# Two hybrid transformer layers: the mixers and the modulation weights put in another order

## The edit

The input projection's units come in another order: those of the recurrence first. Functions `ada_after` and `unit_plan` say which `w_ada` units stand behind which projection unit: sections 1 to 3 in layer 0, sections 4 and 5 in layer 1. A `w_ada` unit is now one block of 128 rows by 2048 columns, where it was 1024 rows by 256 columns, and is used by four matmuls of 512 columns. `middle` puts small TensorE steps (transposes, means, the recurrence's state) between the halves of a projection unit, and VectorE and ScalarE prepare the recurrence during the projection. The recurrence's products are issued in one part, alternating between the halves of the partitions, before the windowed attention's probabilities are transposed; the latent attention's scores, the windowed attention's values and the recurrence's outputs stand between its two softmaxes. Norms, squares and the additions to `xT` go block by block, with the squares on ScalarE. The shared expert's last product comes before the first gather, which uses three banks. The start waits for the vectors and `x` only, and for the rest of the constants later.

```diff
-IN_UNITS = [(C_Q, 256), (C_KV, KVL + ROPE), (C_HQ, 256), (C_ZF, 256), (C_ZB, 256), (C_I, 256),
-            (C_G, 256), (C_FN, 256), (C_SQ, 256), (C_SK, 256)]
+IN_UNITS = [(C_ZF, 256), (C_ZB, 256), (C_HQ, 256), (C_G, 256), (C_I, 256), (C_Q, 256), (C_KV, KVL + ROPE),
+            (C_SK, 256), (C_SQ, 256), (C_FN, 256)]
+J_ZF, J_ZB, J_HQ, J_G, J_I, J_Q, J_KV, J_SK, J_SQ, J_FN = range(10)
...
-OUT_BANK = (5, 0, 1, 2)
...
+OUT_BANK = (2, 3, 4, 1, 6, 0, 2, 3)
+OF_BANK = (2, 3, 4, 1)
+AT_BANK = ((6, 7), (0, 1))
+ADA_BANK = 7
+ADA_IN = ((1, 2, 3), (4, 5))
+ADA_STEP = ((0, 3, 6, 8), (0, 2, 4, 6, 8))
+
+
+def ada_after(l, j):
+
+    turns = len(ADA_STEP[l]) - 1
+    if not 0 <= j < turns * len(ADA_IN[l]):
+        return []
+    k, s = ADA_IN[l][j // turns], j % turns
+    return [(k, b) for b in range(ADA_STEP[l][s], ADA_STEP[l][s + 1])]
...
+        if l == 0:
+            for b in range(ADA):
+                put("ada", 0, b)
+        for j in range(N_IN):
+            put("in", l, j)
+            for k, b in ada_after(l, j):
+                put("ada", k, b)
+        for j in range(N_OUT):
+            put("out", l, j)
+        for j in range(3):
+            put("shared", l, j)
+        at["experts", l] = n
+        n += 6 * NPAIR
+    return at
+
+
+UNIT_AT = unit_plan()
...
+            def ada(k, b):
+                c0 = (k % 3) * UNIT
+                load(UNIT_AT["ada", k, b], w_ada_v[k // 3, :, b:b + 1, c0:c0 + UNIT])
...
-                        ada(U_ADA2 + (k - 1) * PAIR, k)
+                    load(UNIT_AT["in", l, j], w_in_v[l, :, :, c0:c0 + w])
+                    for k, b in ada_after(l, j):
+                        ada(k, b)
...
+            def ada_unit(k, b):
+
+                n = UNIT_AT["ada", k, b]
+                unit_full(pe, n)
+                for c in range(4):
+                    m = mm(ps[32 * c:32 * c + 32, ADA_BANK, :], scond[:, b, :], slot(n)[:, c * 512:(c + 1) * 512],
+                           start=(b == 0), stop=(b == ADA - 1))
+                used(m)
...
+                def middle(j):
+
+                    for k, b in ada_after(l, j - 1):
+                        if b == ADA - 1:
+                            ada_turn(k)
+                    if j == J_I:
...
+                        wait(pe, "flip_copied", l, 1)
+                        for g in range(NG):
+                            m = tr(ps[:, 5, g * T:(g + 1) * T], u2(U_SKV)[:, g, 0:P])
+                        m.then_inc(S["k_turned"][0], 1)
+                        wait(pe, "lat_sq", l, 1)
+                        for b in range(2):
+                            mm(ps[:, 6, 0:TT], C["ones"], cqn[:, b, :], start=(b == 0), stop=(b == 1))
+                        mm(ps[:, 6, TT:2 * TT], C["ones"], rsq[:, 0:TT], start=True, stop=True)\
+                            .then_inc(S["lat_mean"][0], 1)
+                        wait(pe, "recur_ready", l, 1)
+                        for n in range(4):
+                            m = tr(ps[:, 0, n * P:(n + 1) * P], KD[:, n, :])
+                        m.then_inc(S["kd_turned"][0], 1)
+                    if j == J_FN:
+                        wait(pe, "cache_copied", l, 1)
+                        wait(pe, "kd_copied", l, 1)
+                        for n in range(4):
+                            for r in range(2):
+                                h = 2 * (n % 2) + r
+                                m = mm(ps[64 * r:64 * r + 64, 1, n * HD:(n + 1) * HD], KDt[:, n, 64 * r:64 * r + 64],
+                                       Vh[:, n // 2, 0, h * HD:(h + 1) * HD], start=True, stop=True)
+                        m.then_inc(S["st_done"][0], 1)
+                        wait(pe, "lat_rstd", l, 1)
+                        wait(pe, "k_copied", l, 1)
+                        wait(pe, "u_copied", l, J_SQ + 1)
+                        srt = U[:, U_SQ:U_SK + 1, :].rearrange("p i t -> p (i t)").rearrange("p (b t) -> p b t", t=TT)[:, 0:3, T:TT]
+                        mm(ps[:, 6, 0:3 * T], C["swap_s"], srt, start=True, stop=True).then_inc(S["srot_done"][0], 1)
+
+                def feature_major(j, w):
+
+                    bank = into(j)
+                    for h in range(2):
+                        if h == 1:
+                            middle(j)
+                        for b in range(KB):
+                            m = mm(ps[:, bank, h * TT:(h + 1) * TT], w[:, b, h * P:(h + 1) * P], hT[:, b, :],
...
+                    for k, b in ada_after(l, j):
+                        if b == 0:
+                            pe.wait_ge(mod_taken, k)
+                        ada_unit(k, b)
...
+                for j in range(NCK):
+
+                    w = (j + 1) * CK if j < 2 else P
+                    for n in range(8):
+                        for r in range(2):
+                            m = mm(ps[0:w, AT_BANK[r][n // 4], (n % 4) * T + j * CK:(n % 4) * T + (j + 1) * CK],
+                                   Kt[j][64 * r:64 * r + 64, n, 0:w], Qt[64 * r:64 * r + 64, n, j * CK:(j + 1) * CK],
+                                   start=True, stop=True)
+                m.then_inc(S["at_done"][0], 1)
                 transpose_probs(0)
+
+                wait(pe, "at_masked", l, 1)
+                wait(pe, "kr_ready", l, 1)
+                for h in range(MH):
+                    score(ps[:, 0, h * T:(h + 1) * T], qT[:, h, 0:T], kT[:, h, 0, :])
+                    m = score(ps[:, 6 + h // 2, (h % 2) * TT:(h % 2 + 1) * TT], qT[:, h, T:TT],
+                              kT[:, h, 1:3, :].rearrange("p n t -> p (n t)"))
+                m.then_inc(S["scores"][0], 1)
 
                 def swa_v(h, c):
...
-                def within(r):
-                    for n in range(8):
-                        for j in range(NCK):
-
-                            w = (j + 1) * CK if j < 2 else P
-                            m = mm(ps[0:w, 6 - 2 * r + n // 4, (n % 4) * T + j * CK:(n % 4) * T + (j + 1) * CK],
-                                   Kt[64 * r:64 * r + 64, j, n, 0:w], Qt[64 * r:64 * r + 64, n, j * CK:(j + 1) * CK],
-                                   start=True, stop=True)
-                    m.then_inc(S["at_done"][0], 1)
...
                     m.then_inc(S["of_done"][0], 1)
 
+                transpose_probs(1)
+
+                wait(pe, "o_sq", l, 1)
+                mm(B(1), C["mean_h"], Qt[:, 0:4, :].rearrange("p n t -> p (n t)"), start=True, stop=True)\
+                    .then_inc(S["o_mean"][0], 1)
...
+                unit_full(pe, UNIT_AT["out", l, 0])
+                project(0, 0, (4, 5, 6, 7))
+                project(0, 1, (4, 5, 6, 7))
+
+                values(1, lambda h, c: vM[:, (1, 2, 0)[c], h * MV:(h + 1) * MV])
+
                 for j in range(N_OUT):
...
+                    if j == 2:
+                        wait(pe, "p_copied", l, 2)
                     for h in range(2):
+                        if j == 3:
+                            wait(pe, "mix_added", l, h + 1)
                         if j > 0:
-                            project(j, h, others)
-                        m = project(j, h, HG_BLOCKS)
-                    used(m)
-
-                    if j > 0:
-                        wait(pe, "squares2", l, j)
-                        sum_squares(4, j - 1)
-
-
-                if l == 0:
-                    ada_turn(5, 6)
-                wait(pe, "squares2", l, N_OUT)
...
-                def scatter():
+                def scatter(last=False):
 
                     for b in range(KB):
                         for part in (y_hi, y_lo):
                             m = mm(ps[:, b // 2, (b % 2) * TT:(b % 2 + 1) * TT], part[:, b * P:(b + 1) * P], slotT[:],
                                    start=False, stop=False, skip_group_check=True)
-                    m.then_inc(S["scattered"][0], 1)
+                        if last and b % 2:
+                            m.then_inc(S["sums_done"][0], 1)
...
-                    gather(0, i, l * FILLS + i)
-                    if i == 0:
-                        wait(pe, "shid", l, 1)
-                        unit_full(pe, l, U_SH + 2)
-                    for b in (2 * i, 2 * i + 1):
-                        for f in range(2):
-                            m = mm(ps[:, b // 2, (b % 2) * TT:(b % 2 + 1) * TT], w[:, f, b * P:(b + 1) * P],
-                                   hid[:, f * TT:(f + 1) * TT], start=(f == 0 and b % 2 == 0), stop=False,
-                                   skip_group_check=True)
-                used(m)
+                    gather(0, i, l * FILLS + max(i - 2, 0), (4, 5, 6, 4)[i])
...
-                wait(act, "vec_turned", l, 1)
-                copy(lvec[:], ps[:, 0, 0:VROWS], "vec_stored")
+                def square(b, name):
+                    fn(xn[:, b], xT[:, b], ACT.Square).then_inc(S[name][0], 1)
...
+
                 def norm_mod(k):
...
-                                                    lvec[:, R_N1:R_N1 + 8].unsqueeze(2).broadcast_to([P, KB, NG]),
```

(157 more changed lines are left out.)

797 lines of the change are left out of this document (325 added, 472 removed).

## What the kernel has to compute

```python
def trunk_layer(x, cvec, P, l, lb, ropes, cache):
    m = (jnp.einsum('bd,dk->bk', jax.nn.silu(cvec), P['w_ada'][l]) + P['b_ada'][l])[:, None, :]
    sh1, sc1, g1, sh2, sc2, g2 = jnp.split(m, 6, axis=-1)
    h = rmsnorm(x, P['norm1_g'][l]) * (1 + sc1) + sh1
    u = jnp.einsum('btd,dk->btk', h, P['w_in'][l])
    u_mla, u_hg, u_fn, u_swa = jnp.split(u, IN_SPLITS, axis=-1)
    ...
    mix = jnp.einsum('btk,kd->btd', jnp.concatenate([o_mla, o_hg, o_fn, o_swa], axis=-1), P['w_out'][l])
    x = x + g1 * mix
    h = rmsnorm(x, P['norm2_g'][l]) * (1 + sc2) + sh2
    x = x + g2 * moe_ffn(h, ...)
```

## Baseline

| | |
|---|---|
| time, median of 3 runs | 1634.75 us (1629.21 to 1634.9) |
| the profiled execution: its own time, its span | 1633.62 us, 1631.8 us |
| TensorE matmuls busy in the span | 1480.4 us (91%) |
| VectorE, ScalarE busy | 417.1 us, 309.4 us |
| mean granted clock | 0.952 |
| read from HBM | 499.49 MB |
| TensorE busy, 940 to 970 us (layer 1, after its projection) | 20.28 us of 30 |
| TensorE busy and granted clock, 970 to 1000 us | 25.13 us of 30, 0.61 |
| TensorE's waits for `w_ada` units, in all | 33.3 us, 6 times |
| TensorE's first matmul of layer 1's input projection | 865.52 us |

### One profiled run, no edit

How to read it: one execution, slowest core, us unless ns; L and a number is a source line. 1 busy time by engine, 2 the same in 40 slices (tenths; PEclk the granted TensorE clock), 3 DMA queues, 4 the chain that set the end, 5 groups by cost and what they waited for, 6 DMA issues and landing times.

```text
span 1631.8 us, 25771 instructions
## 1 busy us (share of the span) xinstructions
PE 1480.4 (91%) x10585; PEld 1051.8 (64%) x10585; DVE 417.1 (26%) x785; ACT 309.4 (19%) x551; POOL 43.0 (3%) x79
## 2 busy tenths in 40 slices
PE   3899878899999979999977969899999988999995
PEld 2686556676666646666656858676666656666663
DVE  1114301522222212222231161342222221222223
ACT  1133310211111101111112252211111110111111
POOL 3000000300000000000000000000000000000000
PEclk8899879999999999999999986999999999999997
DMA  9747899379999969999992400229999996999990
GB/s 315 243 148 235 268 329 334 109 308 412 422 422 421 409 254 389 420 421 421 421 320 86 147 32 4 103 95 389 418 422 422 420 406 243 410 423 421 417 403 26
DMA packets 146934, 502.03 MB, mean 308 GB/s; under 512 B 8764, under 2 KB 95040, under 8 KB 97600
## 3 DMA queue, kind: packets, MB, share of 16 engines
q1 hardware_dynamic: 144352, 496.38, 77.9%
q0 software_dynamic: 2528, 4.88, 1.0%
HBM read 499.49 MB, written 1.74 MB: 307 GB/s over the span
## 4 chain that ended last, share of the span: by engine, by line
PE 86%; SPq 4%; DVE 3%; DMA 3%; ACT 2%; issue 1%; POOL 0%; DVEq 0%; ACTq 0%
PE ps L1080 27%; PE ps L1107 14%; PE ps L1003 9%; PE ps L1010 8%; PE ps L658 4%; SPq L432 4%; PE ps L908 3%; PE ps L563 3%; DMA ring<-in_w_ada 3%; PE ps L665 3%; PE ps L608 2%; PE ps L842 2%; PE ps L978 2%; PE ps L1044 1%; PE ps L1061 1%
## 5 line engine op out<-in xcount | busy, mean ns | idle before, releaser
L1080 PE MATMUL ps<-ring,hslots 128*64 128x256 f32 x4096 | 453.1, 379 | 7.8 <-issue 5.9
L1080 PEld LDWEIGHTS ps<-ring,hslots 128*64 128x64 f32 x4096 | 297.4, 137 | 178.2 <-issue 43.1
L1107 PE MATMUL ps<-ring,hidT 128*64 128x512 f32 x1024 | 233.8, 598 | 0.0
L1003 PE MATMUL ps<-sel,h_hi 128*128 128x256 f32 x544 | 149.0, 307 | 3.8 <-DVE hslots L1683 3.8
L1107 PEld LDWEIGHTS ps<-ring,hidT 128*64 128x64 f32 x1024 | 67.8, 136 | 118.2 <-issue 109.6
L1003 PE MATMUL ps<-sel,h_lo 128*128 128x256 f32 x544 | 135.5, 282 | 0.0
L1010 PE MATMUL ps<-slotT,y_hi 128*128 128x256 f32 x528 | 130.0, 284 | 5.3 <-DVE y_lo L1722 5.3
L1010 PE MATMUL ps<-slotT,y_lo 128*128 128x256 f32 x528 | 130.0, 284 | 0.0
L1722 DVE SCALAR_TENSOR_TENSOR y_lo<-ps,gslot,y_hi 128x1024 fp32r<-128x1024 f32 x64 | 82.2, 1284 | 177.4 <-ACT y_hi L1359 177.4
L1003 PEld LDWEIGHTS ps<-sel,h_hi 128*128 128x128 f32 x544 | 103.1, 189 | 29.4 <-issue 24.6
L1706 DVE TENSOR_TENSOR hid<-ps,silu_g 128x256 f32<-128x256 f32 x64 | 27.2, 425 | 342.2 <-ACT silu_g L1348 342.2
(11 more groups left out here) (324 smaller groups left out, 1351.2 us busy)
## 6 DMA issues: line engine op xcount, KB each, us to landing
ring<-in_moe_w_gate SPq DMA_DIRECT2D x128, 1024.0 KB, 8.2
ring<-in_moe_w_up SPq DMA_DIRECT2D x128, 1024.0 KB, 9.9
ring<-in_moe_w_down SPq DMA_DIRECT2D x128, 1024.0 KB, 11.5
ring<-in_w_ada SPq DMA_DIRECT2D x48, 1024.0 KB, 11.9
ring<-in_w_in SPq DMA_DIRECT2D x18, 1024.0 KB, 10.3
ring<-in_w_out SPq DMA_DIRECT2D x8, 1024.0 KB, 7.7
ring<-in_sh_w_gate SPq DMA_DIRECT2D x2, 1024.0 KB, 7.3
ring<-in_sh_w_up SPq DMA_DIRECT2D x2, 1024.0 KB, 8.6
```

Of the source, the lines that this page charges most:

```text
L1003: m = mm(o, part[:, g, b * P:(b + 1) * P], sel01[:, buf, g, :], start=(n == 0), stop=(n == 3))
L1080: m = mm(ps[64 * e:64 * e + 64, 5, h * DE:(h + 1) * DE], hslots[:, buf, b, at:at + SLOTS], w[:, b, :], start=(b == 0), stop=(b == KB - 1))
L1107: m = mm(ps[64 * e:64 * e + 64, 6 + c, :], hidT[:, f, 64 * e:64 * e + 64], w[:, f, c * 512:(c + 1) * 512], start=(f == 0), stop=(f == 1))
```

## Timing with the edit

The edit saved 6.7% of the run time.

The changed kernel takes 1524.3 us, the median of 4 runs (1522.44 to 1525.05), against 1632.98 us: a ratio of 0.9332, with a 95% interval of 0.9317 to 0.9346. The profiled executions have spans of 1631.8 and 1523.1 us, 108.7 us apart.

The account below looks back on a forecast made before the run. Outside the expert loops TensorE was taken to set the time, and in layer 0 `w_ada`'s transfers. Savings of 14 + 45 + 9 + 22 = 90 us from 1634.75 gave about 1545 us, 8 in 10 between 1520 and 1575.

Parts of the forecast that it names:

- the start: Start to first projection matmul: using units as they land begins projection near 41 us, not 55.6; 14 us saved.
- layer 0's projection and mixers: Layer 0, projection to output projection: 203 us before, 158 with 24 `w_ada` units in the projection; 45 us saved.
- layer 1's: Layer 1, projection and mixers: mixers save 22 us, `w_ada` units and small steps add 19; 3 saved, perhaps 6 more.
- the change of layers: Between layer 0's expert loop and layer 1's projection: norms by blocks and additions behind the scatter save 9 us.
- the end: After layer 1's last scatter: norms by blocks and additions behind the scatter save 3 us.
- the norms, output projection and gather: Behind the mixers: block norms and shared expert before gather save 7 us per layer; about 4 off for sum-of-squares waits.
- that layer 0 lost its time to `w_ada`: Layer 0, projection to output projection: 203 us because 40 units follow the projection, with waits such as 12 us.
- The mixers' 56 us: Mixers behind the projection, in each layer: busy steps plus short stalls put at 56 us.
- perhaps 6 more: TensorE's gain from a fuller stretch at higher granted clock and from alternating halves: perhaps 6 us.
- The strongest way to lose: Mid-projection steps make TensorE wait for the recurrence chain, about 30 us per layer; about 1650 us; slower given 0.02.

## Looking back

### Why the prediction was right in its total, and wrong in its parts

The forecast was 1545 us with a range of 1520 to 1575; 1524.3 us was measured. It had 90 us saved and there were 108.7, so the direction and the size stood, but two of its steps did not, and part of the nearness is luck. Measured against the terms of its sum, the start gave 5.0 us more than forecast, layer 0's projection and mixers 10.0, layer 1's 5.7, the change of layers and the end 7.9 together; the norms, output projection and gather gave 13 us less, for which 4 had been allowed. Errors of both signs partly cancelled.

**The main cause of the measured outcome** is a shorter stretch of mixers, 61 of the 108.7 us, and not the place of the `w_ada` transfers. With the 40 later `w_ada` units taken out of both kernels, projection and mixers together fall from 151.5 to 120.7 us in layer 0 and from 151.5 to 121.5 us in layer 1, and the whole kernel by 103.1 us. In layer 1, which had no `w_ada` before, the mixers took 78.3 us and take 44.0: TensorE's idle time in them fell from 15.1 to 3.9 us, its busy time from 63.2 to 40.1 us, and its granted clock rose from 0.74 to 0.84. Of the busy time 11.8 us are the recurrence's products alone. Undone one by one in the changed kernel, for both layers together, the new order of the recurrence's products is worth 29.5 us, the products laid over the first softmax 16 us, and the recurrence prepared under the projection 6 us. That makes 51 of the 61, but the parts may overlap, and the first is too large as a share of the 61: with the old order put back these products took 23.7 us in layer 1, where the kernel before spent 19.8 us on them. The rest was not taken apart.

**The step that failed: that layer 0 lost its time to `w_ada`.** The forecast put layer 0's 203 us from projection to output projection down to its 40 units, with a wait of 12 us for data as its sign and a DMA share of 0.44 in the projection, and drew the saving from moving units there. Taken out of the kernel before, the 40 units gave 51.6 us; taken out of the changed one they give 44.5 us. The idle DMA queue was real, and its share in layer 0's projection rose from 0.49 to 1.05, yet it bought about 7 us, because TensorE still pays 0.9 us for each unit, 36 us for 40, and because the kernel before waited only 17.9 us for these units behind its projection. TensorE's waits from 55 to 260 us in the kernel before:

```profile
PE ps L608 <- DMA ring<-in_w_ada: 17.9, 4, 7.2
```

The rest of their transfers already lay under the mixers. The term of 45 us for layer 0 came near (55.0 us measured) only because it was the difference of two stretches and not the price of a cause. With all the units in one block behind the projection the changed kernel takes 39 us more, but that isn't where they had been. It suggests that the two changes are not independent, as mixers of 44 us can cover fewer transfers than mixers of 76. No run has the short mixers with the units still between their steps, so how much of layer 0's gain would be left without the move stays open.

**The mixers' 56 us were mis-sized: 43.7 and 44.1 us.** The projection was forecast at 102 us in layer 0 and took 104.5. For the clock and the alternating halves together the forecast had "perhaps 6 more", in layer 1 alone. The recurrence's products took 9.5 and 10.4 us in layer 1 before and take 8.1 us together after; with their order alone put back they took 23.7 us at a granted clock of 0.55. The term should have been over ten microseconds in each layer. "TensorEngine Tiling (Array Packing)" in the Trainium skill, section Key Properties, says that different tiles can load weights and multiply in parallel. These matmuls contract over 64 partitions, and the trace agrees: 5.3 us of full-clock time with the halves alternating, 13.2 us with them apart, though the run that set them apart also changed the order of the chunks and heads.

**Norms, output projection and gather: 7 us in each layer forecast, -0.1 and 1.1 us measured.** This step failed outright. The forecast priced each shortened wait and nothing that was added. From the output projection's last product to the shared expert's first, layer 1 took 14.7 us before and takes 13.5. In this stretch the norm by blocks starts the next matmul 1.1 us behind the reciprocal root, where it was 3.0, but the squares now are ScalarE's, and they put a table load on the path. ScalarE's timeline before, from the recurrence's norm to the second norm:

```profile
1024.42 0.63 ACT L1146 ACTIVATE rsq<-prP 128x512 f32<-128x512 f32 x1
1025.07 1.28 ACT L1145 ACT_TABLE_LOAD   x1
1053.53 0.48 ACT L1145 ACTIVATE lnv<-ps,epsc 128x256 f32<-128x256 f32 x1 [27.17 <-PE ps L590]
```

and after, where the last square is done at 951.41:

```profile
950.99 0.42 ACT L1168 ACTIVATE HX<-xT 128x256 f32<-128x256 f32 x1 [3.47 <-DVE xT L1626]
951.42 1.28 ACT L1146 ACT_TABLE_LOAD   x1
952.72 0.47 ACT L1146 ACTIVATE lnv<-ps,epsc 128x256 f32<-128x256 f32 x1
953.21 1.28 ACT L1147 ACT_TABLE_LOAD   x1
```

Before, the load for the logarithm was made 27 us early, in idle time; now it comes between the last square and the logarithm, 1.28 us in each norm. "ScalarE: Activation LUTs" in the Trainium skill, section What ACT_TABLE_LOAD costs, has 1283 ns for the load, and the trace agrees with 1.28 us. The same section adds a drain of about 1380 ns; here the trace differs, as the load starts 0.01 us behind the last square and the logarithm 0.02 us behind the load. The output projection itself, to its last product, went from 31.7 to 32.5 us in layer 1 and from 29.6 to 32.5 us in layer 0: the second attention's values and their copy, 2.4 us, now stand inside it, and before they stood ahead of it. And the shared expert's last product ahead of the gather fills a wait but not the path: from the end of its second product to the expert loop it is 14.2 us before and 13.5 us after.

**The start, 19.0 us for 14, the change of layers, 12.6 for 9, and the end, 7.3 for 3, were right in kind and too small.** At the start TensorE was through with the first eight `w_ada` units at 47.1 us and is at 33.0 us now, 14.1 of the 19.0 us, and from there to the projection it takes 3.6 us where it took 8.5. Between 8 and 28 us, 1.56 MB of other constants came beside the units before; now they are held back until 28.1 us. The weights also came faster in rows of 8 KB than in rows of 1 KB. Windows of the kernel before, then after:

```profile
28.00:41.00 13.00, 5.24 (x64) 2.74 (x64) 0.00 (x0) 0.00 (x0) 0.00 (x0) 0.76 1.10 349
7.00:26.00 19.00, 10.43 (x60) 4.38 (x64) 1.84 (x11) 5.10 (x14) 0.00 (x0) 0.84 1.02 424
```

At the two other places additions and squares now follow the scatter by blocks: the sixteen additions end 4.2 us after they begin, where additions and squares before went in turns for 6.4 us at the change of layers. There the 5.1 us of products for the sums of squares also no longer stand behind them, and the first matmul comes 1.1 us behind the reciprocal root and not 6.3.

**The strongest way to lose did not come.** Steps in the middle of the projection were to make TensorE wait for VectorE and ScalarE. The 94.5 us of layer 1's projection have 94.3 us of busy matmuls, and even with the recurrence prepared behind the projection TensorE waited only 3.3 us for it in each layer. The 1650 us forecast for that case stood without a sum.

### What to carry to other kernels

A transfer that a wait names is not what it costs: take the work out of both kernels, and compare the stretches, before the saving is put down to its new place. An idle queue is worth only what its consumer still waits for. Many small matmuls that contract over half of the partitions are worth trying in an order that alternates between the halves, and a long stretch of them can run at the low granted clock as well. Before work goes to ScalarE, look at which table load it moves onto the path; and compare an undone part with where that part really was, not with the simplest place to put it.

### What the runs showed of the hardware

- The 64 products of the recurrence took 23.2 us at a mean granted clock of 0.57 with the halves of the partitions apart, and 6.0 us at 0.89 alternating; in layer 1 23.7 us at 0.55 and 8.1 us at 0.65. With the halves apart the clock fell from 1.00 to 0.50, the lower of the two levels (1.2 of 2.4 GHz), soon after they began (0.97 from 159 to 161 us, 0.50 from 161 us on) and stayed there to their end, though TensorE was busy all the time. In the alternating order it fell as well, in layer 0 near their end and in layer 1 about halfway.
- Weights in rows of 1 KB came at 349 GB/s with a DMA share of 1.10 (28 to 41 us before), weights in rows of 8 KB, with 1 MB of constants between them, at 424 GB/s with a share of 1.02 (7 to 26 us after). So a share near 1 isn't a rate.
- Each reciprocal root by logarithm and exponential on ScalarE has a table load of 1.28 us between the two functions in both kernels.
- The extra visit for an expert with more than 64 tokens costs about 20 us in a layer: 509.8 us with it, 489.0 without.
